# Prompt's first norm and channel transform by token halves, mods and tokens after them; two norms spread thinner

## The edit

The prompt is loaded by block: four pieces of blk 0, then four of blk 1, each piece two channel chunks of 512 tokens. The first norm and the channel transform run for blk 0 and then for blk 1, with blk 1's norm after two of blk 0's quarters. Modulation units 4 to 7 run one after each of blk 1's four channel quarters; the shift tables and the small `shifted(0)` follow, and then all token quarters, blk 0 first, with units 8 to 11 after blk 0's four. In the token transform ACT empties the even output chunk and DVE the odd one, in place of one block each. The fold steps move to other group numbers; their count stays. Farther on, the norm beside the sample's up-projection (`norm("p.a")`) takes a step at every second group, and the sample's norm beside the prompt's attention (`norm("s.a")`) skips every second group of the value projections.

```diff
-        QUARTERS = (("c", 0), ("c", 1), ("t", 0), ("c", 2), ("t", 1), ("c", 3), ("t", 2), ("t", 3))
+        CHANNELS = [(blk, q) for blk in range(2) for q in range(4)]
-        ACT_FOLD = (12, 15, 18, 22, 26, 30, 36, 40, 44, 50, 52, 54)
-        DVE_FOLD = (20, 24, 28, 33, 37, 41, 44, 47) + tuple(range(48, 56))
+        ACT_FOLD = (20, 23, 26, 29, 32, 34, 40, 43, 46, 50, 52, 54)
+        DVE_FOLD = (27, 30, 33) + tuple(range(43, 56))
...
 # qkv_step
-                next(nb, None)
+                if share == 2 or count[0] % 2:
+                    next(nb, None)
+                count[0] += 1
...
 # PE; ACT and DVE in the same order
             m00 = mods(mod_units(0, 0))
-            first_norm(m00)
+            for _ in range(4):
+                next(m00, None)
+            first_norm(0)
             pe.wait_ge(*L_F.of("dft256"))
-            for i, (kind, q) in enumerate(QUARTERS):
-                if kind == "c":
-                    over_channels(q, lambda: None)
-                else:
-                    over_tokens(q, lambda: None)
-                if i == 0:
-                    for _ in range(4):
-                        next(m00, None)
-                if i == 1:
-                    shifted(0)
-                if 1 <= i <= 4:
+            for i, (blk, q) in enumerate(CHANNELS):
+                if i == 2:
+                    first_norm(1)
+                over_channels(blk, q, lambda: None)
+                if i >= 4:
+                    next(m00, None)
+            shifted(0)
+            for i, (blk, q) in enumerate(CHANNELS):
+                over_tokens(blk, q, lambda: None)
+                if i < 4:
                     next(m00, None)
...
-            bg2 = chain(norm("p.a"), sparse(mods(MODS1[18:]), 8))
+            bg2 = chain(sparse(norm("p.a"), 2), sparse(mods(MODS1[18:]), 4))
...
 # DVE, over_tokens: one output chunk of two, in place of one block of two
-                        if blk == 1:
+                    if lh:
...
 # POOL
-            pool.wait_ge(*L_XP[6].of(6))
+            pool.wait_ge(*L_XP[1, 2].of((1, 2)))
...
 # SP
-            for c in range(8):
-                sp.dma_start(out=Xp[:, c], in_=xT_in["p"][:, c * 1024:(c + 1) * 1024]).then_inc(*L_XP[c].up(c, 16))
-            sp.wait_ge(*L_XP[6].of(6))
+            for blk in range(2):
+                for i in range(4):
+                    sp.dma_start(out=Xp[:, 2 * i:2 * i + 2, blk * 512:(blk + 1) * 512],
+                                 in_=xp[:, 2 * i:2 * i + 2, blk * 512:(blk + 1) * 512]).then_inc(*L_XP[blk, i].up((blk, i), 16))
+            sp.wait_ge(*L_XP[1, 2].of((1, 2)))
```

More of the change, by code:

```diff
@@ L149, in emit @@
             sig[n] for n in ("l_c", "l_g", "l_b", "l_s", "l_f", "l_xo", "l_xh", "l_dx", "l_bmc", "out"))
-        L_XP = [sig["l_xp%d" % i] for i in range(8)]
+        L_XP = {(blk, i): sig["l_xp%d" % (4 * blk + i)] for blk in range(2) for i in range(4)}
         L_D = [sig["l_d%d" % i] for i in range(4)]
@@ L323, in bank_p @@
             i = UNITS_P.index(x)
-            return banks[6] if i >= 7 and i % 2 else banks[7]
+            return banks[6] if i >= 9 and i % 2 else banks[7]
         def nothing(n):
@@ L363, in qkv_step @@
         def qkv_step(nb, at, vb, share):
+            count = [0]
             def step():
-                next(nb, None)
+                if share == 2 or count[0] % 2:
+                    next(nb, None)
+                count[0] += 1
                 if vb:
@@ L523, in project, with first_norm @@
                     w8.ended(n8, MM, n)
-            def first_norm(m00):
+            def first_norm(blk):
                 for c in range(8):
-                    if c < 4:
-                        next(m00, None)
-                    for blk in range(2):
-                        pre_stat("p.f", c, blk)
+                    pre_stat("p.f", c, blk)
             def shifted(cd):
@@ L543, in shifted, with over_channels @@
                 m.then_inc(*MM.up(n))
-            def over_channels(q, step):
-                for tc in range(8):
-                    n = ("cd", q, tc)
+            def over_channels(blk, q, step):
+                for tc in range(4):
+                    n = ("cd", blk, q, tc)
                     b = open_in(psum, n)
-                    blk, o = tc // 4, (tc % 4) * 128
                     for cc in range(2):
-                        if tc % 4 == 0:
+                        if tc == 0:
                             pe.wait_ge(*HP.of((2 * q + cc, blk)))
-                        m = pe.matmul(b.rearrange("p (t n) -> p t n", t=2), lhsT=hT_t["p", blk][:, 2 * q + cc, o:o + 128],
+                        m = pe.matmul(b.rearrange("p (t n) -> p t n", t=2), lhsT=hT_t["p", blk][:, 2 * q + cc, tc * 128:tc * 128 + 128],
                                       rhs=dft256[:, 0:2, cc], start=cc == 0, stop=cc == 1)
@@ L556, in over_channels, with over_tokens @@
                     step()
-            def over_tokens(q, step):
-                pe.wait_ge(*EVA.of(("cd", q, 6)))
-                pe.wait_ge(*EVD.of(("cd", q, 7)))
+            def over_tokens(blk, q, step):
+                pe.wait_ge(*EVA.of(("cd", blk, q, 2)))
+                pe.wait_ge(*EVD.of(("cd", blk, q, 3)))
                 for lh in range(2):
[L562 to L572, removed]
+                    n = ("dft", "p", 2 * q + lh, blk)
+                    b = open_in(psum, n)
+                    for half in range(2):
+                        for s2 in range(2):
+                            for t in range(2):
+                                m = pe.matmul(b[:, half * 256:(half + 1) * 256],
+                                              lhsT=AB_p[:, q, 4 * blk + 2 * half + s2, t * 256 + lh * 128:t * 256 + lh * 128 + 128],
+                                              rhs=dft256[:, 2 * t, s2], start=s2 + t == 0, stop=s2 + t == 2)
+                    m.then_inc(*MM.up(n))
+                    step()
             def dft_s(step):
@@ L679, in weigh @@
                         pe.wait_ge(*LNV.of(("s.a", "pre", 0)))
-                    elif i == 7:
+                    elif i == 9:
                         pe.wait_ge(*LNV.of(("s.a", "pre", 1)))
                     else:
-                        pe.wait_ge(*OO.of(UNITS_P[i - 1 if i < 7 else i - 2]))
+                        pe.wait_ge(*OO.of(UNITS_P[i - 1 if i < 9 else i - 2]))
                     pT = pt_p.tile(x)
@@ L1026, in project, with first_norm @@
                         step()
-            def first_norm():
+            def first_norm(blk):
                 for c in range(8):
[L1030 to L1035, removed]
+                    act.wait_ge(*L_XP[blk, c // 2].of((blk, c // 2)))
+                    act.activation(out=hT_t["p", blk][:, c], in_=X("p", c, blk), func=AF.Square).then_inc(
+                        *SQ.up(("p.f", "pre", blk, c)))
+                rstd_of(("p.f", "pre", blk))
             def prep_s():
@@ L1058, in prep_s, with over_channels, over_tokens @@
                     yield
-            def over_channels(q, step):
-                for tc in range(8):
-                    n = ("cd", q, tc)
+            def over_channels(blk, q, step):
+                for tc in range(4):
+                    n = ("cd", blk, q, tc)
                     if tc % 4 != 3:
                         act.wait_ge(*MM.of(n))
-                        act.activation(out=AB_p[:, q, tc], in_=psum.tile(n), func=AF.Copy).then_inc(*EVA.up(n))
+                        act.activation(out=AB_p[:, q, 4 * blk + tc], in_=psum.tile(n), func=AF.Copy).then_inc(*EVA.up(n))
                         psum.ended(n, EVA, n)
                     step()
[L1069 to L1076, removed]
+            def over_tokens(blk, q, step):
+                n = ("dft", "p", 2 * q, blk)
+                act.wait_ge(*MM.of(n))
+                act.activation(out=fT_p[blk][:, 2 * q], in_=psum.tile(n), func=AF.Copy).then_inc(*EVA.up(n))
+                step()
+                step()
             def dft_s(step):
@@ L1200, in act_program @@
             act.wait_ge(*L_S.of("scal"))
-            first_norm()
+            first_norm(0)
             ps = prep_s()
             step = at_groups(ps, ACT_FOLD, [0])
[L1204 to L1208, removed]
+            for i, (blk, q) in enumerate(CHANNELS):
+                if i == 2:
+                    first_norm(1)
+                over_channels(blk, q, step)
+            for blk, q in CHANNELS:
+                over_tokens(blk, q, step)
             project("p.f", step)
@@ L1221, in act_program @@
             ffn_down("p.0", lambda: next(bg, None))
-            bg2 = norm("p.a")
+            bg2 = sparse(norm("p.a"), 2)
             ffn_up("s.0", lambda: next(bg2, None))
@@ L1401, in ffn_down, with first_norm @@
                         step()
-            def first_norm(m00):
-                for _ in range(4):
-                    next(m00, None)
+            def first_norm(blk):
                 avec = pre_vecs("p.f")[0]
```

(52 more changed lines are left out.)

## The program it belongs to

```python
for i in range(2):
    g = norm_g[i]
    sh_m, sc_m, gt_m, sh_f, sc_f, gt_f = split(silu(cond) @ ada_w[i] + ada_b[i], 6)
    h = rmsnorm(x, g[0]) * (1 + sc_m) + sh_m
    if i == 0:    # 4 groups of 256 channels, FFT over tokens and over the group's channels
        m = fft2(h.reshape(b, s, 4, 256), axes=(1, 3)).real.reshape(b, s, d) @ fourier_w_out
    else:         # prompt: dense attention; sample: 2-D neighbourhood + cached context
        m = attention(h @ w_qkv) @ w_out
    x = x + gt_m * rmsnorm(m, g[1])
    f = rmsnorm(x, g[2]) * (1 + sc_f) + sh_f
    x = x + gt_f * rmsnorm((silu(f @ w_gate[i]) * (f @ w_up[i])) @ w_down[i], g[3])
```

## The kernel as it stood

| what | before |
|---|---|
| median time | 1353.04 us |
| profiled execution: its own time / span | 1352.29 us / 1350.7 us |
| spans of the 8 cores | 1336.2 to 1350.7 us |
| granted TensorE clock, mean of each core | 0.975 to 0.981 |
| busy share of the span: PE, ACT, DVE, POOL | 91%, 43%, 39%, 11% |
| PE busy in 0-20, 20-40 us | 0.56, 9.29 us |
| PE busy in 40-50, 50-60, 60-70, 70-80 us | 5.41, 2.41, 6.84, 7.70 us |
| PE busy in 80-90, 90-100, 100-110 us | 6.83, 9.79, 6.74 us |
| DMA share in 40-90 us / 90-110 us | 1.02 to 1.04 / 0.50 to 0.51 |

### One profiled run, no edit

How to read it: one execution, slowest core, us unless ns; L and a number is a source line. 1 busy time by engine, 2 the same in 40 slices (tenths; PEclk the granted TensorE clock), 3 DMA queues, 4 the chain that set the end, 5 groups by cost and what they waited for, 6 DMA issues and landing times.

```text
span 1350.7 us, 21924 instructions; the slowest of 8 cores (1336.2 to 1350.7 us)
## 1 busy us (share of the span) xinstructions
PE 1230.8 (91%) x7290; PEld 609.9 (45%) x7418; DVE 529.7 (39%) x946; ACT 581.2 (43%) x1070; POOL 146.2 (11%) x265
## 2 busy tenths in 40 slices
PE   2478989999999999999978999998999999999995
PEld 1153435444444445555544554563344444444442
DVE  0477770822210084220174341564666632117203
ACT  2386566631112275112367755664545314234121
POOL 1100600001100101100100000112111000101100
PEclk9789979999999999999989999999999999999997
DMA  8985863367866736754644553555747344847991
GB/s 199 201 176 156 139 165 64 65 105 136 148 112 112 121 63 109 142 106 86 106 109 110 116 129 70 96 94 91 131 78 119 52 75 83 142 91 116 170 229 63
DMA packets 48971, 157.86 MB, mean 117 GB/s; under 512 B 5953, under 2 KB 12129, under 8 KB 48610
## 3 DMA queue, kind: packets, MB, share of 16 engines
q0 software_dynamic: 34752, 124.17, 54.3%
q1 hardware_dynamic: 14114, 32.28, 7.2%
HBM read 265.91 MB, written 14.68 MB: 208 GB/s over the span
## 4 chain that ended last, share of the span: by engine, by line
PE 75%; DVE 7%; issue 6%; DMA 6%; ACT 4%; SPq 0%; DVEq 0%; POOL 0%; ACTq 0%; another core or an unknown queue 0%; POOLq 0%
PE ps L453 33%; PE ps L492 18%; PE ps L517 7%; PE ps L635 5%; DVE tn L1320 3%; DMA Xp<-xT_p 2%; DMA w<-adaW 2%; PE ps L652 2%; PE ps L411 2%; DMA w<-guW 1%; PE ps L588 1%; PE ps L606 1%; PE ps L741 1%; PE ps L692 1%; DVE tn L1338 1%
## 5 line engine op out<-in xcount | busy, mean ns | idle before, releaser
L453 PE MATMUL ps<-hT_p,w 128*128 128x512 bf16 x1367 | 313.5, 379 | 5.5 <-issue 2.4
L453 PEld LDWEIGHTS ps<-hT_p,w 128*128 128x128 bf16 x1408 | 131.8, 98 | 162.6 <-issue 14.0
L981 ACT ACTIVATE sq<-ps 128x512 bf16<-128x512 f32 x112 | 64.0, 571 | 255.0 <-PE ps L492 201.0
L453 PE MATMUL ps<-hT_s,w 128*128 128x512 bf16 (+1 forms) x864 | 164.5, 343 | 5.4 <-ACT hT_s L951 2.9
L492 PE MATMUL ps<-act_p,wd 128*128 128x512 bf16 x689 | 155.7, 379 | 0.9
L1002 ACT ACTIVATE sg<-ps 128x512 f32<-128x512 f32 (+1 forms) x110 | 61.4, 558 | 213.1 <-PE ps L453 213.0
L453 PEld LDWEIGHTS ps<-hT_s,w 128*128 128x128 bf16 x880 | 85.5, 98 | 77.9 <-issue 8.6
L492 PEld LDWEIGHTS ps<-act_p,wd 128*128 128x128 bf16 x704 | 68.6, 98 | 82.1
L1382 DVE TENSOR_TENSOR act_s<-sg,ps 128x512 bf16<-128x512 f32 (+1 forms) x66 | 40.1, 608 | 120.3 <-PE ps L453 119.5
L1192 ACT ACTIVATE pT_s<-ps 128x512 bf16<-128x512 f32 x112 | 63.3, 596 | 54.8 <-DVE ps L1629 34.2
L1320 DVE TENSOR_TENSOR tn<-msb_s,rst 128x512 f32<-128x512 f32 (+1 forms) x48 | 29.1, 607 | 135.4 <-ACT rst L924 135.3
(11 more groups left out here) (161 smaller groups left out, 1675.4 us busy)
## 6 DMA issues: line engine op xcount, KB each, us to landing
w<-guW POOLq DMA_DIRECT2D x77, 512.0 KB, 6.6
w<-adaW POOLq DMA_DIRECT2D x48, 512.0 KB, 9.0
wd<-dW POOLq DMA_DIRECT2D x28, 704.0 KB, 8.2
stage<-xtok_s SPq DMA_DIRECT2D x16, 512.0 KB, 18.9
w<-qkW POOLq DMA_DIRECT2D x16, 512.0 KB, 6.2
bm<-BM POOLq DMA_DIRECT2D x16, 384.0 KB, 8.5
wx<-guW POOLq DMA_DIRECT2D x11, 512.0 KB, 12.8
Xp<-xT_p SPq DMA_DIRECT2D x8, 512.0 KB, 23.8
```

Of the source, the lines that this page charges most:

```text
L453: m = pe.matmul(b[:, 0:w], lhsT=wt[:, half, dc], rhs=hT_t[g, blk][:, dc], start=dc == 0, stop=dc == 7)
L981: act.activation(out=t, in_=psum.tile(n)[:, 0:w], func=AF.Square).then_inc(*SQ.up(x))
```

## Measured

About level: a run takes 0.25% less time than it did.

The changed kernel takes 1349.39 us (median of 14 runs) beside 1352.75 us for the one before (median of 14 runs); the ratio is 0.9975, 95% interval 0.9963 to 0.9986. That is 3.4 us faster where 8 us were forecast, and within 0.3%. Runs disturbed by the chip's slower state (one of the 14 before, two of the 14 after) are left out of the ratio and not of the medians.

What follows compares the result with a forecast made beforehand. Up to the projection the prediction took the kernel as bound first by DMA, then by ACT and DVE. From 1353 us it took 6.5 for the earlier projection and 1.5 for thinner norms, giving 1345 us, range 1337 to 1353.

Steps and rivals of the forecast that it cites:

- the term that was to bring 6.5 us: Start of the kernel up to the prompt's projection: filling ACT's wait starts the projection 6 to 7 us earlier, entered as 6.5 us.
- the one put at 1.5 us: Attention's exponentials, where PE waited 5.0 us: thinner norms take away ACT and DVE work, allowed 1 to 2 us.
- the last token chunk at 97 to 98 us: Before the projection: after unit 11 at about 82 us, 10 us of folds and some 5 us of copies; before, 104.4 us.
- ACT's idle 15.6 us: Wait for unit 7's weights: the change fills ACT's 15.64 us of idleness with channel quarters and ACT's first folds.
- Token quarters from 63 us: Start: all channel quarters through when unit 7's weights land, still about 62 us, so token quarters follow from 63 us.
- From there the shift lasts to the end: From the projection on: PE is over 90% busy, so the 6 to 7 us lead lasts to the kernel's end.
- 1 to 2 us for the thinner norms: Attention's exponentials, where PE waited 5.0 us: less ACT and DVE work from the norms, a gain of 1 to 2 us.
- The other side: Start: ACT and DVE blocked on unlanded tiles hold PSUM banks, PE stalls at low clock; 1358 us, slower given 0.10.
- The slower two-chunk loads: Prompt's loads at the start: in the slower case they add to PE's stall, for 1358 us in all.

## Afterwards

### Why the prediction was wrong

**Main cause of the outcome.** The gain of 3.4 us comes from the thinner norm beside the prompt's attention, with the later second PSUM bank that belongs to it. With only that part put into the kernel before, the time fell to 1346.55 us (0.9949), and the attention stage from 157.5 to 150.9 us. The rework of the start, to which the prediction gave 6.5 of its 8 us, took 1352.87 us alone (1.0007, interval 0.9991 to 1.0022), next to nothing. The thinner norm beside the sample's up-projection, with the modulation units behind it, costs about 2 us: with both at their old pace the changed kernel took 1344.99 us. By the starts of the stages, as medians over the cores, the change costs 0.8 us up to the channel part of the sample's transform, 0.4 from there to the sample's up-projection and 2.5 in its up- and down-projection, and wins 6.4 in the attention stage and 0.4 behind it, 3.1 in all; measured were 3.4. The time lies within the forecast range of 1337 to 1353 us, but by luck: the term that was to bring 6.5 us brought nothing, and the one put at 1.5 us brought all of it.

**The step that failed: the last token chunk at 97 to 98 us, so that the projection starts 6 to 7 us earlier.** ACT's idle 15.6 us were filled as said, and the projection's first group of matmuls started 10.4 us earlier. But its second group needs the last token chunk of the second block, and that one came only 1.7 us earlier (DVE's last correction, the small addition that finishes a chunk, ended at 102.3 us instead of 104.0, medians of the cores). Two things went against the sum. First, modulation unit 11 (the last of twelve small matmul tasks with a weight load each), behind which these token groups stand, was to run at 82 us instead of 84.46; it ran at 84.0 us instead of 82.7 (medians), so later and not earlier. Its load waits for the ring buffer of unit 7, four units before, and unit 7 now stands behind the second block's last channel quarter: it ran at 67.1 us instead of 60.2, so the load of unit 11 was issued at 68.2 us instead of 61.3 and landed at 83.2 instead of 80.1 (medians). Second, behind unit 11 the prediction put 10 us of fold steps (DVE's background work for the sample's transform) and 5 us of copies. On the profiled core 18.2 us passed, from 83.66 us over the first of the four fold steps at 89.36 to the end of the last correction at 101.84. The 104.4 us that the prediction took as the time before was not the last chunk either, but the copy before it; the last correction ended at 105.75 us on that core.

TensorE stood still for 1.27 us before the first group and for 7.76 us before the second, whose eight matmuls took 3.45 us at 1.2 GHz instead of 1.89. The prediction priced neither this hole nor the clock behind it. The Trainium skill, "TensorE: Matmul & The Clock Gate", section "HAM oscillation — how this bites in real kernels", says of a kernel that waits for DMA between its groups of matmuls that TensorE is throttled again in the wait and starts the next group slow. The trace agrees for this wait for DVE, with 3.45 us for what takes 1.89.

That this hole took the lead is shown. With four fold steps moved behind the last correction (three of the four that stood in front of it, and the next one) and nothing else changed, the wait fell from 9.0 to 1.3 us, the sample's transform began 6.9 us earlier (128.1 instead of 135.0 us) and the kernel took 1338.39 us (0.9891). So the new start keeps a lead once these steps are out of DVE's way. How much of this gain the new start is needed for is not shown: the kernel before also had three fold steps between 93.5 and 103.8 us, in front of its last correction, with waits of TensorE of 2.6 and 2.9 us for corrections, and no run moved the steps in the old order of the start.

**Token quarters from 63 us: wrong, at little cost.** All channel quarters were to be through when unit 7's weights land, at 62 us. The weights landed at 61.1 us, but the last channel quarter ended at 67.3 (medians). On the profiled core the last scaled pieces of the second block came at 51.07 us, as before, and not a few us sooner, and TensorE then waited 1.27 and 1.95 us for ACT's copies, behind ACT's own folds. The token quarters began at 73.6 us. The shift tables come after the channel part, and DVE had folds in front of its last copies and of the tables; TensorE waited 5.8 us for them. On the profiled core unit 11's weights landed at 82.4 us and were used at 83.5, so most of this delay was hidden.

**"From there the shift lasts to the end": wrong.** The three kernels with the new start and its hole needed longer for the sample's transform over tokens: 54.5 us in the changed kernel, 54.6 with the start alone and 55.2 with the up-projection's norm at its old pace, against 50.9 and 50.8 in the two with the old start (medians of eight cores). The waits there are alike (about 4 us). What differs is the clock: with (1 - clock) summed over 134 to 200 us the median core loses 3.4 us with the old start and 6.8, 6.8 and 7.7 us with the new one. It ate the last 1.0 us of the lead. With the folds moved the stage took 51.8 us and the loss was 4.3 us, so most of the excess went with the hole, but there the cores spread from 1.7 to 13.7 us. Why the clock stays low for longer was not isolated and stays open.

**1 to 2 us for the thinner norms: a term too small and a sign missed.** The prediction looked at one wait, 5.0 us, and gave the two thinned norms one joint price. The one in the attention took 3 us of waits away and 3.4 us of half clock beside them. The one beside the up-projection was counted as a help. Its half pace pushes the six modulation loads that follow it, which share a ring of four buffers with the gate and up weights, into the last 25 groups, and TensorE waits 6.4 us for weights where it had waited 3.7 us for ACT. The old pace takes these waits away; that the shared ring is what makes them is read from the code and not tested by itself.

**The other side.** The forecast's worst case, ACT and DVE blocked on tiles that hadn't landed so that TensorE stalls at the low clock, for 1358 us, was close in mechanism: fold work in front of a correction did make TensorE stall and run its next matmuls at the low clock. It was DVE, and it was busy (9.65 of 10 us from 90 to 100 us) and not blocked; the cost was about the lead itself, so the start ended level and not slower. The slower two-chunk loads that it feared did not show: the first channel quarter began 5.2 us earlier.

### What to carry to other kernels

When background work is dealt out by group numbers, look at the last group that a next stage's second piece needs, and put no background step in front of it: moving four steps was worth 9 to 11 us here, three times the whole change. A lead at a stage's first instruction is no gain; compare the starts of the stage after it, as medians over the cores, since one core of each trace can even give the wrong sign (unit 11 came 1 us earlier by the slowest core of each, and 1.3 us later by the medians). Price a wait on TensorE with the slow clock that follows it, which was 1.6 us behind the hole of 7.8 us and as much as the waits themselves in the attention stage. Price each thinned task by itself, since thinning one frees an engine and may push weight loads together where the ring is too shallow for them.

### What the runs showed of the hardware that was not expected

The granted clock stayed at half through long stretches in which TensorE was never idle by the profile. The sample's transform in the profile after, core 1:

```profile
165.00:170.00 5.00, 3.31 (x30) 1.54 (x28) 4.79 (x10) 3.35 (x6) 0.53 (x1) 1.00 1.02 153
170.00:175.00 5.00, 5.00 (x31) 1.87 (x29) 4.79 (x14) 4.02 (x8) 0.53 (x1) 0.50 1.06 156
175.00:180.00 5.00, 5.00 (x14) 1.29 (x13) 3.80 (x8) 3.43 (x6) 0.00 (x0) 0.50 0.59 102
180.00:185.00 5.00, 5.00 (x15) 1.48 (x14) 2.08 (x4) 2.85 (x5) 0.00 (x0) 0.50 0.00 0
185.00:190.00 5.00, 4.51 (x31) 1.80 (x31) 3.27 (x6) 2.52 (x5) 0.00 (x0) 0.79 0.00 0
```

It fell after a slice with 3.31 us of 5 busy and then stayed at 0.50 for 15 us at 5.00 of 5 busy, in a stage whose matmuls have 400 columns and, one in five, a single row of weights. Core 0 did not fall there at all in the same execution, and lost nothing, though it had a slice just like it:

```profile
170.00:175.00 5.00, 3.32 (x30) 1.57 (x29) 4.77 (x10) 3.21 (x5) 0.53 (x1) 1.00 1.04 183
175.00:180.00 5.00, 4.59 (x36) 1.86 (x34) 4.90 (x14) 4.17 (x7) 0.53 (x1) 1.00 1.06 183
```
